# Two small memsets on GpSimd in front of each gather from the first expert table

## The chip, the core and the metric

The kernel runs on one core of a Trainium2 chip. The metric is device time in microseconds of one execution, the median over several runs. A profile is one further execution, recorded by the hardware profiler; its times are microseconds from the span's start.

## The reference, cut to what matters

Two transformer blocks over 256 tokens of width 1024. The change lies in the first block's feed-forward part, which looks up experts token by token:

```
def token_block(xt):                      # 128 tokens, width 1024
    q = (xt @ wq).reshape(128, 8, 2, 128)
    s = einsum('thcd,hckd->thck', q, sub_keys)
    top_s, top_i = top_k(s, 16)
    cand = top_s[:, :, 0, :, None] + top_s[:, :, 1, None, :]
    best_s, best_c = top_k(cand.reshape(128, 8, 256), 16)
    expert = i1 * 128 + i2                # one of 16384 rows, from top_i and best_c
    w = softmax(best_s)
    act = gelu(einsum('thkd,td->thk', u[expert], xt))
    return einsum('thk,thkd->td', w * act, v[expert])
```

Each token has 8 heads with 16 experts each, so 128 rows of `u` and 128 rows of `v`. Around it stand two mixers before, a gated embedding after, and a whole second block with two further feed-forward parts. All is float32.

## The kernel before, in words

The five engines each run their own program, written out by hand, and meet at semaphores. The 256 tokens are two tiles of 128, one token a partition. The expert work of a tile is cut in four units of two heads; there are eight units (`UNITS`), each with 32 rows a token (`UROWS`). One gather is an indirect DMA that brings one row of 1024 floats to each of 128 partitions, for one place of one unit. So there are 256 gathers from the first table (`gather_u`, line 3289, the gather itself at 3294) and 256 from the second (`gather_v`, line 3297, the gather at 3305). GpSimd issues them all on one queue.

Order on GpSimd: first the 32 gathers of unit 0 from the first table. Then for every unit `u` and place `b` one gather of unit `u + 1` from the first table, and one of unit `u` from the second (lines 3312 to 3322), so the two tables take turns; the last unit has value gathers only.

Where rows go and what frees a place: first-table rows go to eight places in `arena` (`GATHER_SLOTS`). VectorE multiplies each with its token and sums it up (line 2823, `products`), which counts up `u_used`; a gather waits until the row eight places before it is used. Value rows go to twelve places (`VALUE_SLOTS`) in `mixed`, `reset`, `aTm`, `proj`, `wX` and the weight ring. TensorE multiplies a value row with a diagonal matrix of 128 weights, in four matmuls at line 1352, and counts up `v_pe_used`; in the last unit VectorE takes most rows (line 2852). ScalarE makes the diagonals (line 2054) in eight places. A value gather waits until its place's former row is used.

In between VectorE selects the experts of the units to come (lines 2768 to 2816: best of keys, best of sums, `route`), which gives the indices for the gathers.

After the gathers GpSimd clears `aTm` and `reset`, which were value places, for the second block: it waits for the finished sum (`h_ready`), sets `aTm` to 0, `reset` to 1 and, behind a wait for that, every 64th element of `reset` to 0. The semaphore `blanked` counts these memsets, together with one of `rows` at the very start (line 3242). VectorE waits for its last value in `chunk_decays` (line 2419), a long way behind.

Of the kernel before, what the change touches and what calls it, by code (L numbers as in the profile page):

```python
# [23 lines left out]
P = 128  # L24
# [19 lines left out]
UNITS = PH // HPAIR * TT  # L44
UROWS = HPAIR * TOPK
# [251 lines left out]
def two_blocks(nc, a, consts, out):  # L297

    with ExitStack() as ctx:
        def sb(name, shape, dt=F32):  # L300
            return ctx.enter_context(nc.sbuf_tensor(name, shape, dt))
# [60 lines left out]
        gates = sb("gates", [P, TT, 24])  # L362
        routes = sb("routes", [P, UNITS * UROWS], U32)
        dots = sb("dots", [P, UNITS * UROWS])
        gatew = sb("gatew", [P, UNITS * UROWS])
        ps = ctx.enter_context(nc.psum_tensor("ps", [P, 8, 512], F32))

# [6 lines left out]
        def block(i, n=1):  # L374
            return arena[:, i:i + n, :].rearrange("p a n -> p (a n)")

        def grid(ap, b, c):
            return ap.rearrange("p (b c) -> p b c", b=b, c=c)
# [5 lines left out]
        def pair(turn):  # L384
            return psf[:, turn * 1024:(turn + 1) * 1024]
# [25 lines left out]
        def raw_scores(u):  # L411
# [16 lines left out]
        gain_in, ident_in, consts_in, first_in, blanked, rows_in, w1_in, small_in, keys_in = map(sem, (  # L428
            "gain_in", "ident_in", "consts_in", "first_in", "blanked", "rows_in", "w1_in", "small_in", "keys_in"))
# [91 lines left out]
        def slot(i, of=ring):  # L521

            at, side, _, _ = RING_PLACE[i]
            return of[:, at, 2048 * side:4096]
# [104 lines left out]
        def read_out(i):  # L629

            turn_, used = PLAN[i]
            return pair_read[turn_], used[turn_] + 1
# [17 lines left out]
        def root_over(heads):  # L650

            return root_row[:].unsqueeze(1).broadcast_to((P, heads, T))
# [5 lines left out]
        def _(sp):  # L658
            for tt in range(TT):
                sp.dma_start(h[:, tt, :], a["x"][0, tt * P:(tt + 1) * P, :]).then_inc(x_in[tt], 16)  # L660
            for i, (name, c) in enumerate(CHUNKS):
# [5 lines left out]
                if (name, c) == ("peer_wq", 1):  # L667
# [6 lines left out]
                    sp.wait_ge(tile_turned, 2 * TILE_TURNS.index(("out1", 1)) + 2)  # L674
                    sp.dma_start(mixed[:].rearrange("p a (k n) -> p (a k) n", k=2), early[:, 4:8, :]).then_inc(beside_loaded, 16)
                at, _, _, free = RING_PLACE[i]
                if free:
                    sp.wait_ge(chunk_done, free)
# [22 lines left out]
        def _(pe):  # L701
# [126 lines left out]
            def split_unit(i, half, steps, last_step, tiles=None):  # L828

                j = MIX_AT[i, half]  # L830
                _, lo, hi = mix_weights(j)
                turn_name = [m for m in MIX_TURNS if MIX_FIRST[m] <= i][-1]
                pe.wait_ge(mix_hi, scalar_casts(j))
# [1425 lines left out]
        def _(dve):  # L2259
# [128 lines left out]
            def mix_split(j):  # L2388

                w, lo, hi = mix_weights(j)  # L2390
                if MIX_HOME[j][0] == "proj":
                    w, lo = (x.rearrange("p (t k) n -> p t k n", t=TT) for x in (w, lo))
                if j in VECTOR_CASTS:
                    dve.wait_ge(*loaded(MIX_UNITS[j][0]))
                    before = [j_ for j_ in range(j) if MIX_HOME[j_] == MIX_HOME[j]]
                    dve.wait_ge(*(mix_free(before[-1]) if before else (qk_turned, 8)))
                    link(v.tensor_copy(hi, w))
                else:
                    dve.wait_ge(mix_hi, scalar_casts(j))
                v.tensor_tensor(lo, w, hi.bitcast(F32), ALU.subtract).then_inc(mix_lo, 1)  # L2400
# [15 lines left out]
            def chunk_decays():  # L2416

                dve.wait_ge(cl_log, 2)
                dve.wait_ge(blanked, 3)
                v.tensor_tensor_scan(block(4), reset[:], block(3), 0.0, ALU.mult, ALU.add).then_inc(cl_diff, 1)  # L2420
                mix_split(odd + 6)
                dve.wait_ge(chunk_done, i1 + 3)
                v.tensor_tensor(grid(block(2), HH, T), grid(pair(PLAN[i1 + 2][0]), HH, T), root_over(HH), ALU.mult)\
                    .then_inc(pair_read[PLAN[i1 + 2][0]], 1)
                mix_split(odd + 7)
                dve.wait_ge(cl_exp, 3)
                for n in (1, 2):
                    dve.wait_ge(*read_out(i1 + n))
                tails_of_chunks()
                v.tensor_tensor(block(7), block(7), block(2), ALU.mult)  # L2430
                v.tensor_tensor(block(3), block(3), block(0), ALU.mult)
                keys_of_chunks(1)

            def tails_of_chunks():

                cum = grid(block(4), HH * NCH, CH)
                end = cum[:, :, CH - 1:CH].broadcast_to((P, HH * NCH, CH))
                v.tensor_tensor(grid(block(5), HH * NCH, CH), end, cum, ALU.subtract).then_inc(cl_diff, 1)

            def keys_of_chunks(n):  # L2440

                dve.wait_ge(cl_exp, 2 * n + 2)
                v.tensor_tensor(block(1), block(1), block(2), ALU.mult).then_inc(cl_ready, 1)
# [753 lines left out]
            dve.wait_ge(cl_log, 2)  # L3197
            link(v.scalar_tensor_tensor(block(3), block(5), -1.0 / 16.0, block(6), ALU.mult, ALU.add))
            chunk_decays()
            for j in (8, 9, 10):  # L3200
                mix_split(odd + j)
# [14 lines left out]
            for half_ in range(2):  # L3216
# [6 lines left out]
                at = slice(512 * half_, 512 * half_ + 512)  # L3223
# [16 lines left out]
        def _(pool):  # L3240
# [44 lines left out]
            def route_of(u, b):  # L3285

                return bass.IndirectOffsetOnAxis(ap=routes[:, u * UROWS + b:u * UROWS + b + 1], axis=0)

            def gather_u(u, b):

                n = u * UROWS + b
                if n >= GATHER_SLOTS:
                    pool.wait_ge(u_used, n - GATHER_SLOTS + 1)
                pool.indirect_dma_start(arena[:, b % GATHER_SLOTS, :], None, a["peer_u"][0], route_of(u, b))\  # L3294
                    .then_inc(u_landed[b % GATHER_SLOTS], 16)

            def gather_v(u, b):

                held = rows_in_slot(u, b)
                if held:  # L3300
                    if v_on_pe(*held[-1]):
                        pool.wait_ge(v_pe_used, pe_rows_before(*held[-1]) + 1)
                    else:
                        pool.wait_ge(v_dve_used, vec_rows_before(*held[-1]) + 1)
                pool.indirect_dma_start(v_slots[value_slot(u, b)], None, a["peer_v"][0], route_of(u, b))\  # L3305
                    .then_inc(v_landed[value_slot(u, b)], 16)

            pool.wait_ge(idx_ready, 1)
            for b in range(UROWS):
                gather_u(0, b)  # L3310
            pool.wait_ge(chunk_done, CHUNK_AT["peer_wq"] + 3)
            for u in range(UNITS):
                if u + 1 < UNITS:
                    pool.wait_ge(idx_ready, u + 2)
                for b in range(UROWS):
                    if u + 1 < UNITS:
                        gather_u(u + 1, b)
                    if (u, b) == (0, len(query_rows)):
                        pool.wait_ge(sk_done, UNITS - TT)
                    if (u, b) == (0, len(query_rows) + 1):  # L3320
                        pool.wait_ge(sk_done, UNITS)
                    gather_v(u, b)
            pool.wait_ge(h_ready, 3)
            pool.memset(aTm[:], 0.0)
            pool.memset(reset[:], 1.0).then_inc(blanked, 1)
            pool.wait_ge(blanked, 2)
            pool.memset(grid(reset[:], HH * NCH, CH)[:, :, 0], 0.0).then_inc(blanked, 1)


# [17 lines left out]
```

## Time and profile before

| | |
|---|---|
| median of 3 runs | 1531.95 us (1530.49 to 1537.11) |
| span of the profiled execution | 1607.1 us; the page gives no other time of it |
| TensorE matmul busy | 1394.8 us, 87% of the span |
| VectorE busy | 1048.3 us, 65% |
| ScalarE busy | 587.4 us, 37% |
| GpSimd busy | 516.5 us, 32% |
| gathers' queue (q0) | 272.63 MB, 45.0% of 16 engines' span |
| mean granted TensorE clock | 0.940 |

The page is read from the top: busy time of each engine, then 40 slices of the span, then the chain of waits that ended last. "Busy" for GpSimd is its own instructions, a gather's issue among them; the transfer itself runs later, on the DMA engines, and shows as DMA share and GB/s. A share can show as slightly over 1. In a timeline each line is one instruction or a run of like ones: start, duration, engine, line, operation, tiles, and in brackets the idle time of the engine before it with what ended it. "issue" means that the profile shows nothing that was waited for; "remote" that a semaphore ended the wait but its source is not known.

### The profile page before, as it was taken

How to read it: one execution, taken by the hardware profiler on the slowest of the kernel's cores; microseconds unless marked ns; L12 is line 12 of the kernel's file. 1: busy time of each engine (PE TensorE's matmuls, PEld its weight loads, DVE VectorE, ACT ScalarE, POOL GpSimd, SP SyncE). 2: the span in 40 equal slices, each digit the busy share in tenths (PEclk: the TensorE clock that was granted, in tenths of full speed). 3: DMA queues.
4: the chain of work that ended last, by engine and by line, in shares of the span. 5: the costliest groups of instructions: out<-in, count | busy, mean ns of one | idle time of the engine just before them, and what ended most of it. 6: DMA issues, size and time to landing. Idle time of an engine off the chain costs nothing.

```text
span 1607.1 us, 16314 instructions
## 1 busy us (share of the span) xinstructions
PE 1394.8 (87%) x5950; PEld 935.5 (58%) x5950; DVE 1048.3 (65%) x1860; ACT 587.4 (37%) x908; POOL 516.5 (32%) x554
## 2 busy tenths in 40 slices
PE   8999967876876678777777779999999999999998
PEld 7965666322332223222233337888888898688887
DVE  4646679555656556655646567677898466679873
ACT  4553221221111111111112316874665356456652
POOL 4000046666666666666667750000000000000000
PEclk9999998988988988987788899999999999999999
DMA  9532379899999999999999995424565464355642
GB/s 301 189 105 92 111 299 400 313 353 370 361 383 358 361 366 361 371 373 374 355 367 378 365 349 198 158 105 157 160 207 185 157 210 158 105 179 188 208 166 99
DMA packets 162751, 413.69 MB, mean 257 GB/s; under 512 B 11249, under 2 KB 57579, under 8 KB 162544
## 3 DMA queue, kind: packets, MB, share of 16 engines
q0 software_dynamic: 75664, 272.63, 45.0%
q1 hardware_dynamic: 86832, 139.94, 25.6%
q8 instruction: 48, 0.79, 0.2%
q14 instruction: 31, 0.25, 0.0%
q10 hardware_dynamic: 176, 0.07, 0.0%
HBM read 411.56 MB, written 1.05 MB: 257 GB/s over the span
## 4 chain that ended last, share of the span: by engine, by line
PE 66%; issue 12%; POOL 6%; DMA 5%; DVE 4%; another core or an unknown queue 3%; ACT 3%; DVEq 0%; SPq 0%; ACTq 0%
PE ps L1352 19%; PE ps L1516 9%; PE ps L1536 7%; PE ps L854 7%; PE ps L1524 5%; POOL arena L3294 3%; DMA ring<-in_peer_v,routes 2%; PE ps L1211 1%; PE ps L1507 1%; PE ps L1255 1%; PE ps L1239 1%; POOL ring L3305 1%; PE ps L1269 1%; PE ps L1279 1%
## 5 line engine op out<-in xcount | busy, mean ns | idle before, releaser
L2823 DVE SCALAR_TENSOR_TENSOR arena<-arena,ps 128x1024 f32<-128x1024 f32 x256 | 306.2, 1219 | 197.7 <-DMA arena<-in_peer_u,routes 155.4
L3294 POOL DMA_INDIRECT arena<-in_peer_u,routes x256 | 247.4, 966 | 116.7 <-issue 73.7
L2054 ACT ACTIVATE state<-cst,gatew 128x128 f32<-128x128 f32 x236 | 86.0, 396 | 476.2 <-remote 206.1
L1352 PE MATMUL ps<-ring,state 128*128 128x512 f32 x308 | 167.5, 676 | 80.0 <-issue 70.4
L2386 DVE TENSOR_TENSOR w_lo<-ring,w_hi 128x2048 fp32r<-128x2048 f32 x66 | 151.0, 2290 | 71.8 <-ACT w_hi L2201 71.8
L1352 PEld LDWEIGHTS ps<-ring,state 128*128 128x128 f32 x308 | 60.4, 210 | 177.5 <-issue 177.0
L1516 PE MATMUL ps<-x_both,w_hi 128*128 128x512 f32 x640 | 160.3, 393 | 0.0
L2201 ACT ACTIVATE w_hi<-ring 128x2048 fp32r<-128x2048 f32 x66 | 125.9, 1911 | 68.2 <-PE ps L1536 49.8
L1352 PE MATMUL ps<-mixed,state 128*128 128x512 f32 x156 | 95.7, 759 | 41.5 <-issue 30.9
L1516 PEld LDWEIGHTS ps<-x_both,w_hi 128*128 128x128 f32 x640 | 115.2, 189 | 20.5
L1352 PE MATMUL ps<-wX,state 128*128 128x512 f32 x156 | 81.6, 665 | 26.5 <-issue 24.9
L1352 PEld LDWEIGHTS ps<-mixed,state 128*128 128x128 f32 x156 | 36.5, 245 | 100.6 <-issue 84.9
L3305 POOL DMA_INDIRECT ring<-in_peer_v,routes x84 | 81.5, 970 | 39.5 <-issue 21.1
L1524 PEld LDWEIGHTS ps<-x_both,w_lo 128*128 128x128 f32 x640 | 87.2, 191 | 6.4 <-DVE w_lo L2386 0.3
L1524 PE MATMUL ps<-x_both,w_lo 128*128 128x256 f32 x640 | 89.3, 283 | 0.0
L1352 PE MATMUL ps<-proj,state 128*128 128x512 f32 x160 | 78.7, 615 | 7.4 <-DMA proj<-in_peer_v,routes 4.0
L1352 PEld LDWEIGHTS ps<-wX,state 128*128 128x128 f32 x156 | 31.3, 208 | 72.1 <-issue 71.8
L1352 PEld LDWEIGHTS ps<-proj,state 128*128 128x128 f32 x160 | 30.9, 199 | 51.9 <-issue 47.9
L854 PE MATMUL ps<-lo_ring,m_hi 128*128 128x512 f32 x208 | 56.6, 396 | 0.0
L1536 PE MATMUL ps<-w_lo,g_hi 128*128 128x512 f32 x176 | 54.5, 391 | 0.0
L1536 PE MATMUL ps<-w_hi,g_hi 128*128 128x512 f32 x176 | 54.4, 390 | 0.0
L1536 PE MATMUL ps<-w_hi,g_lo 128*128 128x512 f32 x176 | 54.2, 390 | 0.0
(547 smaller groups left out, 2516.9 us busy)
## 6 DMA issues: line engine op xcount, KB each, us to landing
ring<-in_ffn_w_up SPq DMA_DIRECT2D x22, 2048.0 KB
ring<-in_ffn_w_down SPq DMA_DIRECT2D x10, 2048.0 KB
ring<-in_even_w_in SPq DMA_DIRECT2D x7, 2048.0 KB
ring<-in_w_in SPq DMA_DIRECT2D x6, 2048.0 KB
ring<-in_odd_w_in SPq DMA_DIRECT2D x6, 2048.0 KB
ring<-in_peer_wq SPq DMA_DIRECT2D x3, 2048.0 KB
ring<-in_w_out SPq DMA_DIRECT2D x2, 2048.0 KB
arena<-in_peer_u,routes POOLq DMA_INDIRECT x256
```

The lines of the kernel that those rows point to most:

```text
L854: last = mm(o, x_[:, k_, tile * P:(tile + 1) * P], row_of(w, k), start=(step == k_ == 0), stop=(ends and k_ == KD - 1), skip_group_check=True)
L1211: last = mm(ps[:, b, T * j:T * (j + 1)], (lo_ if step == 2 else hi_)[:, k, j * P:(j + 1) * P], in_row(x_, k), start=(step == k == 0), stop ...
L1352: last = mm(ps[:, 4 + 2 * (u // PAIR_UNITS) + half_, :], diags[n % DIAGS], v_slots[value_slot(u, b)][:, 512 * half_:512 * half_ + 512], st ...
L1516: mm(ps[:, 4 * (c % 2) + 2 * u + f, :], hi[:, k, f * P:(f + 1) * P], x_both[:, :, k, :], start=(k == 0), stop=(k == KD - 1), skip_group_ch ...
L1524: last = mm(ps[:, 4 * (c % 2) + 2 * u + f, 0:T], lo[:, k, f * P:(f + 1) * P], x_hi[:, k, :], start=False, stop=(k == KD - 1), skip_group_c ...
L1536: last = mm(ps[:, 4 + 2 * tt + half_, :], g_[:, 2 * c + k, tt * P:(tt + 1) * P], w[:, k, 512 * half_:512 * half_ + 512], start=(c == k == ...
L2054: do(diags[n % DIAGS], ident, ACT.Copy, scale=gatew[:, u * UROWS + b:u * UROWS + b + 1]).then_inc(diag_ready, 1)
L2201: do(w_hi[j % 2][:], w, ACT.Copy).then_inc(hi_ready, 1)
L2386: v.tensor_tensor(w_lo[j % 2][:], w, w_hi[j % 2][:].bitcast(F32), ALU.subtract).then_inc(lo_ready, 1)
L2823: v.scalar_tensor_tensor(row, row, 1.0, token_tile(u // PAIR_UNITS), ALU.mult, ALU.mult, accum_out=dots[:, b:b + 1]).then_inc(u_used, 1)
L3294: pool.indirect_dma_start(arena[:, b % GATHER_SLOTS, :], None, a["peer_u"][0], route_of(u, b))\
L3305: pool.indirect_dma_start(v_slots[value_slot(u, b)], None, a["peer_v"][0], route_of(u, b))\
```

## The change

In front of each gather from the first table GpSimd sets two places of 32 partitions by one element to zero, in a new tile `paces` that nothing reads. Each of the 512 memsets has a place of its own: gathers alternate between the lower and the upper 64 partitions, and every second gather goes on by one column. Value gathers have none in front. The very last memset counts up `blanked`; the later waits on that semaphore move up by one, and GpSimd waits for it in front of clearing `aTm`.

```diff
+        paces = sb("paces", [P, UNITS * UROWS // 2])
...
-                dve.wait_ge(blanked, 3)
+                dve.wait_ge(blanked, 4)
...
             def gather_u(u, b):
 
                 n = u * UROWS + b
+                for part in range(2):
+                    at = 64 * (n % 2) + 32 * part
+                    pace = pool.memset(paces[at:at + 32, n // 2:n // 2 + 1], 0.0)
+                if n + 1 == UNITS * UROWS:
+                    pace.then_inc(blanked, 1)
                 if n >= GATHER_SLOTS:
                     pool.wait_ge(u_used, n - GATHER_SLOTS + 1)
                 pool.indirect_dma_start(arena[:, b % GATHER_SLOTS, :], None, a["peer_u"][0], route_of(u, b))\
...
             pool.wait_ge(h_ready, 3)
+            pool.wait_ge(blanked, 2)
             pool.memset(aTm[:], 0.0)
             pool.memset(reset[:], 1.0).then_inc(blanked, 1)
-            pool.wait_ge(blanked, 2)
+            pool.wait_ge(blanked, 3)
             pool.memset(grid(reset[:], HH * NCH, CH)[:, :, 0], 0.0).then_inc(blanked, 1)
```

## Rows read from the trace of the kernel before

**Rows 1.** Stages: us, busy of PE, PEld, DVE, ACT, POOL; clock, DMA share, GB/s.

```profile
200.00:289.00 89.00, 64.88 (x386) 58.69 (x384) 71.78 (x185) 15.81 (x30) 42.11 (x44) 0.88 0.85 329
289.00:960.00 671.00, 500.77 (x1003) 200.54 (x1004) 387.69 (x846) 122.04 (x290) 450.48 (x469) 0.87 0.96 365
960.00:1115.00 155.00, 150.50 (x758) 123.15 (x757) 114.51 (x171) 102.85 (x132) 1.97 (x3) 1.00 0.44 154
...
1315.00:1607.00 292.00, 286.68 (x1553) 241.46 (x1551) 208.14 (x229) 148.47 (x155) 0.00 (x0) 1.00 0.48 163
```

**Rows 2.** Windows, GpSimd's gathers alone: line 3294 first, then line 3305.

```profile
289.00:960.00 671.00, 209.95 (x218) 0.87 0.96 365
...
289.00:960.00 671.00, 240.53 (x251) 0.87 0.96 365
```

**Rows 3.** Timeline of GpSimd: start, duration, instruction, idle time before it.

```profile
266.09 0.94 POOL L3294 DMA_INDIRECT arena<-in_peer_u,routes  x1 [2.73 <-remote]
...
278.51 0.94 POOL L3294 DMA_INDIRECT arena<-in_peer_u,routes  x1 [0.30 <-issue]
288.99 0.94 POOL L3305 DMA_INDIRECT wX<-in_peer_v,routes  x1 [9.54 <-PE ps L1291]
```

**Rows 4.** Windows of 20 us: one in which GpSimd never waits.

```profile
640.00:660.00 20.00, 14.86 (x32) 5.40 (x31) 12.03 (x35) 1.31 (x4) 15.12 (x17) 1.00 1.03 412
```

**Rows 5.** Windows of 2 us: a stall, and the two behind it.

```profile
484.00:486.00 2.00, 0.00 (x0) 0.00 (x0) 0.00 (x0) 0.00 (x0) 0.04 (x1) 1.00 1.03 410
...
488.00:490.00 2.00, 0.70 (x1) 0.50 (x2) 1.15 (x7) 1.14 (x2) 0.93 (x1) 0.50 0.51 203
490.00:492.00 2.00, 2.00 (x3) 0.68 (x2) 1.97 (x5) 1.96 (x7) 1.44 (x2) 0.50 0.63 154
```

**Rows 6.** Timeline of all engines over the same stall.

```profile
481.18 0.07 DVE L2772 MATCH_VALUE_LOAD state<-k2tok,proj 128x8 f32 x1
...
482.44 0.28 DVE L2772 MATCH_REPLACE8 state<-k2tok,proj 128x128 f32<-128x128 f32 x1 [1.18 <-issue]
483.11 0.94 POOL L3294 DMA_INDIRECT arena<-in_peer_u,routes  x1 [0.30 <-issue]
488.78 0.49 DVE L2775 MAX8 k2tok<-state 128x8 f32<-128x128 f32 x2 [6.05 <-remote]
488.84 0.40 ACT L2054 ACTIVATE state<-cst,gatew 128x128 f32<-128x128 f32 x1 [8.01 <-remote]
489.02 0.93 POOL L3305 DMA_INDIRECT aTm<-in_peer_v,routes  x1 [4.97 <-remote]
```

**Rows 7.** Chain of waits about the end of the gathers: start, us, what.

```profile
956.87 6.79 DMA aTm<-in_peer_v,routes
...
967.07 7.56 PE ps L854 x32
```

**Rows 8.** Timeline of GpSimd: memsets at the start and behind the gathers.

```profile
0.24 0.10 POOL L3335 MEMSET const-float32-0.0<- 128x1 f32 x1 [0.24 <-issue]
0.28 0.10 POOL L3335 MEMSET const-float32-1.0<- 128x1 f32 x1
0.31 0.10 POOL L3335 MEMSET const-bfloat16-1.0<- 128x1 bf16 x1
0.34 0.10 POOL L3335 MEMSET const-uint8-127<- 128x1 uint8 x1
...
1.68 0.71 POOL L3248 DMA_DIRECT2D mixed<-in_hg_out_norm  x1 [0.31 <-POOL mixed L3242]
...
967.31 0.95 POOL L3325 MEMSET reset<- 128x1024 f32 x1
968.32 0.13 POOL L3327 MEMSET reset<- 128x16 f32 x1
```

**Rows 9.** Groups of GpSimd's instructions: busy us, mean ns, idle before.

```profile
L3324 POOL MEMSET aTm<- 128x1024 f32 x1 | 1.0, 953 | 8.6 <-DVE h L2862 8.6
...
L3327 POOL MEMSET reset<- 128x16 f32 x1 | 0.1, 129 | 0.1
...
L3335 POOL MEMSET const-float32-0.0<- 128x1 f32 x1 | 0.1, 98 | 0.2 <-issue 0.2
```

## The prediction

> **What bounds the kernel now.** I read the busy time by stage first, because the change touches one stage only. In [rows 1] the gathers run from 200 to 960 us. After them TensorE is busy for 150.5 of 155 and 286.7 of the last 292 us, so those stages are bound by TensorE and nothing on GpSimd reaches them. From 289 to 960 us no compute engine is full: TensorE has 500.8 of 671 us, VectorE 387.7, ScalarE 122.0. GpSimd has 450.5 and the DMA share is 0.96. What sets this stage is the stream of gathers: 218 from the first table and 251 from the second [rows 2].
>
> Next the stream in order of time. When nothing holds GpSimd it issues a gather every 1.242 us, ten of them from 266.09 to 278.51: 0.94 busy and 0.30 idle that the profile lays to "issue" [rows 3]. A gather moves 128 rows of 4 KB, 524,288 bytes, so this is 422 GB/s. A stretch at that pace shows 412 GB/s at a DMA share of 1.03 [rows 4]. When GpSimd stops and the queue drains, the engines move 410 GB/s [rows 5]: 1.279 us a gather. So two bounds stand 3% apart, the issue (1.242) and the transfers (1.279).
>
> But the stage needs 671/469 = 1.431 us a gather, more than either. The difference sits in stalls like that of [rows 6]. ScalarE stands still from 480.8, VectorE from 482.7 and GpSimd from 484.1, all to about 489 us, and the transfers go on at 410 GB/s [rows 5]. The reader should look at VectorE at 482.44: it stood 1.18 us between the two halves of one match_replace, with no semaphore between them ("issue"), and then 6.05 us in front of a step that waits for VectorE alone. This is no late landing.
>
> Now the times. The span is 1607.1 us; the median of the plain runs is 1531.95, that is 75.2 us less. The page gives no other time of the profiled execution, and I take the span for it. At full pace the 469 gathers need 469 x 1.242 = 582.5 us. From the first at 288.99 [rows 3] to the end of the last at 956.87 + 0.94 [rows 7] they took 668.8: an excess of 86.3 us. No other stage has 75 us to give, since TensorE is nearly full there. So I read the stalls as mostly an effect of being traced: a plain run has 668.8 - 75.2 = 593.6 us for its gathers, 1.266 us each, between the two bounds, and only 593.6 - 582.5 = 11.1 us of slack over GpSimd's own pace. This is the step on which the forecast rests.
>
> **The change part by part.** Added: two memsets of 32 partitions by one element before each of 256 gathers, 512 instructions on GpSimd. They stand ahead of the wait on `u_used`, so where that wait holds they run inside it at no cost. Behind them on GpSimd stand the gather itself, and then the value gather of the same turn; VectorE's products wait for the first, TensorE for the second.
>
> In the first stage they cost nothing: GpSimd is busy 42.1 of 89 us there [rows 1], and the stage waits for routes and products on VectorE. 38 of the 256 gathers lie there.
>
> For the other 218 the trace has no memset of this size between two gathers, so I bound it. Lowest: nothing, if the pair runs inside the 0.30 us that is idle anyhow. The kernel's first four memsets, of one element, start 0.24, 0.28, 0.31 and 0.34 us into the span, some 0.033 us apart [rows 8], and last 0.098 each [rows 9]. By the spacing alone a pair costs 2 x 0.033 = 0.066 us. If the gather must wait for the end of the second, it costs 0.033 + 0.098 = 0.13. One after the other they cost 2 x 0.098 = 0.20. Highest: each behaves like the 16-element memset of line 3327 that waits for its forerunner, 0.129 busy [rows 9] and 0.06 idle before it (the one of line 3325 ended at 967.31 + 0.95 = 968.26, it started at 968.32 [rows 8]), so 0.38 the pair. I take 0.13, by the rows of the nearest size, and because the DMA behind the memset of line 3242 keeps its 0.31 us of idle time [rows 8], the same as a gather behind a gather [rows 3]: the gap seems to belong to the DMA, and the memsets come on top.
>
> The Trainium skill (Perfetto Trace Analysis, section GPSIMD Engine Instruction) calls the shown duration of a GpSimd instruction unreliable and wants the spacing of starts instead. By it the pair would cost the 0.066 us of the rows above, 14.4 us in all and 3 beyond the slack, and the time would be 1535. No row here has the spacing of a gather behind such a memset, so the trace does not decide.
>
> Sum: 218 x 0.13 = 28.3 us on GpSimd's stream, less 11.1 us of slack, is 17.2 us. It reaches the end in full: the chain of waits goes from the last value gather through its landing to TensorE's next stage [rows 7]. 1531.95 + 17.2 = 1549. On the profiled execution I expect less, for a slower stream leaves the transfers less of a queue: the stalls there may shrink.
>
> Costed at nothing: the new tile `paces` (nothing reads it), the semaphore step of the last memset (the wait for 2 on `blanked` comes after a wait for the finished sum, 8.6 us of idle time [rows 9]), and the thresholds of 3 and 4. The cover of the last is gone only if that sum came before the last memset, which it can't, as the sum needs the values behind it.
>
> **The rivals.**
>
> No change. Either the pair runs inside the 0.30 us, or the transfers bind in plain runs and GpSimd has to wait for free places anyway. For it: 1.266 us a gather is nearer to 1.279 than to 1.242, and at 1.279 a turn of two gathers leaves 2 x 0.037 = 0.074 us, enough for a pair at 0.066. Against it: 0.13 is more than that. Time 1532, up to 1538. The Trainium skill (DMA: Bandwidth & Descriptors, section Where 436 GB/s comes from) puts the limit of one core's share of HBM at some 358 GB/s when the neighbour streams as well; a gather would then take 1.46 us and hide the memsets wholly, 1532 again. The 412 GB/s in [rows 4] and 410 in [rows 5] contradict that here.
>
> Faster. The stalls are no effect of the tracing: a queue that is fed at 422 GB/s and drains at 410 grows until everything stands still, and in plain runs too. The memsets lower the feed to 1,048,576 bytes in 2.48 + 0.13 = 2.61 us, 402 GB/s, below what drains, and the queue never fills. For it: after a stall the DMA engines run half empty ([rows 5]: 203 and 154 GB/s) until GpSimd has refilled them. Against it: there would have to be 75 us elsewhere by which plain runs are shorter, and I find no place. Price: if stalls worth half of the 86.3 us stood in plain runs, dropping them gives back 43 and the memsets take 28: 1517; it decides as soon as more than 28 us of such stalls are in a plain run. In the extreme, with all 86.3 in plain runs, 1532 - 86 + 28 = 1474.
>
> Costlier. The memsets don't overlap: at 0.20 the pair costs 43.6 - 11.1 = 32 us, 1564; at 0.38, 82.8 - 11.1 = 72 us, 1604.
>
> **How the numbers follow.** Forecast (0.13, 1541 to 1560): 0.38. Costlier: 0.12. No change: 0.27. Faster: 0.23. Half a per cent, 7.7 us, is about what a measurement of this kernel can tell from no change. Slower by more than that: 0.38 + 0.12 = 0.50; within: 0.27; faster: 0.23. The range goes from 1512, which holds the half-stalled form of the faster case, to 1566, which holds the costlier one at 0.20; the ends beyond are left out. The likeliest case alone has 1541 to 1560.
>
> **What would show it.** In the profile of the changed kernel a turn of two gathers without a wait should last 2.61 us, not 2.48: 2.48 means the pair is hidden, 2.55 the spacing price, 2.7 and more the costlier case. If the faster case holds, the stalls of several engines at once between 289 and 960 us are gone and the plain time falls too; if they are an effect of tracing, the span shrinks and the plain time does not. The stages after 960 us must keep their lengths. The prediction is wrong if the plain time falls below 1524 or if the turn is not longer.

## The result, and the profile after

The changed kernel takes 1540.57 us (median of 5 runs, 1538.8 to 1541.65), the kernel before 1530.91 in the same session (5 runs, 1530.49 to 1537.11): a ratio of 1.0059, with a 95% interval of 1.0048 to 1.0071. It is slower by 9.7 us. The forecast was 1549, slower by 17: the direction held, and the forecast size is nearly double the measured one.

The profiled execution of the changed kernel has a span of 1539.0 us and a time of 1540.77, so the time is the span plus 1.8. By that measure the trace of before on which the forecast rests (span 1607.1, clock 0.940) shows an unusually slow execution: the timed runs of before have spans near 1529. A second profile of before, the first experiment below, has one of 1528.8, and what follows compares with that one.

Busy time by stage of the changed kernel, which answers to [rows 1] (us; PE, PEld, DVE, ACT, POOL; clock, DMA share, GB/s):

```profile
260.00:890.00 630.00, 476.54 (x1026) 174.60 (x1024) 409.74 (x903) 126.64 (x292) 501.82 (x926) 1.00 1.02 400
...
898.00:1055.00 157.00, 154.73 (x811) 129.10 (x810) 115.47 (x180) 105.23 (x139) 1.98 (x3) 1.00 0.44 151
...
1260.00:1539.00 279.00, 273.55 (x1453) 228.86 (x1451) 198.63 (x219) 140.26 (x149) 0.00 (x0) 1.00 0.47 159
```

GpSimd is now busy for 501.8 of 630 us, and the stages behind are bound by TensorE as before. GpSimd's groups, with busy us, mean ns and the idle time before them, show 512 memsets that are busy 91 ns each, 46.6 us in all:

```profile
L3300 POOL DMA_INDIRECT arena<-in_peer_u,routes x256 | 249.3, 974 | 51.1 <-DVE arena L2824 13.9 <-issue 0.2
L3295 POOL MEMSET paces<- 32x1 f32 x512 | 46.6, 91 | 35.3 <-DVE routes L2817 15.4
```

Busy time is not the price. GpSimd's timeline shows that:

```profile
266.01 0.94 POOL L3311 DMA_INDIRECT reset<-in_peer_v,routes  x1 [0.30 <-issue]
266.99 0.22 POOL L3295 MEMSET paces<- 32x1 f32 x2
267.35 0.93 POOL L3300 DMA_INDIRECT arena<-in_peer_u,routes  x1
268.59 0.94 POOL L3311 DMA_INDIRECT aTm<-in_peer_v,routes  x1 [0.31 <-issue]
```

The value gather ends at 266.95. The pair starts 0.04 later, lasts 0.22, and the next gather starts 0.14 behind its end. That makes 0.40 between the two gathers where the kernel before has 0.30 [rows 3]. So a part of the old gap now holds the memsets, and a turn of two gathers is longer by about 0.10: 2.58 here, from 266.01 to 268.59. The median over the stage is 2.585, against 2.484 in the second profile of before.

The end of the gathers and the clearing behind it, as in [rows 7, 9], in GpSimd's timeline of the changed kernel:

```profile
888.93 0.93 POOL L3311 DMA_INDIRECT aTm<-in_peer_v,routes  x1 [0.31 <-PE ps L1353]
898.25 0.96 POOL L3331 MEMSET aTm<- 128x1024 f32 x1 [8.39 <-DVE h L2863]
```

The last gather ends at 889.86, and 8.39 us later the finished sum is there. From 898.25 to the end of the span are 640.75 us.

### The profile page after: what moved, and what is told of

Same layout as the page of the kernel before. It is cut to its first block, busy times and chain, and to the rows that moved or that the text cites. A ratio compares the mean times of both kernels' runs of the same rounds, so it can differ in the third digit from the quotient of the medians.

```text
span 1539.0 us, 16821 instructions
## 1 busy us (share of the span) xinstructions
PE 1362.3 (89%) x5950; PEld 901.1 (59%) x5950; DVE 1050.9 (68%) x1860; ACT 589.9 (38%) x908; POOL 563.8 (37%) x1066
## 4 chain that ended last, share of the span: by engine, by line
PE 51%; POOL 19%; DMA 11%; DVE 9%; issue 7%; ACT 3%; DVEq 0%; ACTq 0%; SPq 0%
PE ps L1517 10%; POOL arena L3300 9%; PE ps L1537 8%; PE ps L855 8%; DMA arena<-in_peer_u,routes 6%; PE ps L1525 5%; PE ps L1353 5%; POOL ring L3311 3%; DMA ring<-in_peer_v,routes 2%; DVE arena L2824 2%; POOL proj L3311 2%; POOL paces L3295 2%; POOL wX L3311 2%; PE ps L1212 1%; PE ps L1508 1%
## 5 line engine op out<-in xcount | busy, mean ns | idle before, releaser
L2824 DVE SCALAR_TENSOR_TENSOR arena<-arena,ps 128x1024 f32<-128x1024 f32 x256 | 309.4, 1221 | 209.6 <-DMA arena<-in_peer_u,routes 208.0
L1353 PE MATMUL ps<-ring,state 128*128 128x512 f32 x308 | 150.0, 610 | 48.2 <-ACT state L2055 24.4
L1353 PEld LDWEIGHTS ps<-ring,state 128*128 128x128 f32 x308 | 52.5, 189 | 142.9 <-ACT state L2055 71.7
L1353 PE MATMUL ps<-mixed,state 128*128 128x512 f32 x156 | 77.3, 621 | 27.0 <-ACT state L2055 14.2
L1353 PE MATMUL ps<-wX,state 128*128 128x512 f32 x156 | 76.2, 611 | 26.1 <-ACT state L2055 15.0
L3311 POOL DMA_INDIRECT ring<-in_peer_v,routes x84 | 79.7, 949 | 25.6 <-issue 22.5
L1353 PEld LDWEIGHTS ps<-proj,state 128*128 128x128 f32 x160 | 27.2, 189 | 76.6 <-issue 42.7
L1353 PEld LDWEIGHTS ps<-mixed,state 128*128 128x128 f32 x156 | 27.3, 193 | 75.0 <-issue 39.4
L1353 PEld LDWEIGHTS ps<-wX,state 128*128 128x128 f32 x156 | 26.4, 189 | 75.4 <-ACT state L2055 38.4
L3295 POOL MEMSET paces<- 32x1 f32 x512 | 46.6, 91 | 35.3 <-DVE routes L2817 15.4
```

The costliest lines, as they stand in the source:

```text
L1353: last = mm(ps[:, 4 + 2 * (u // PAIR_UNITS) + half_, :], diags[n % DIAGS], v_slots[value_slot(u, b)][:, 512 * half_:512 * half_ + 512], st ...
L2824: v.scalar_tensor_tensor(row, row, 1.0, token_tile(u // PAIR_UNITS), ALU.mult, ALU.mult, accum_out=dots[:, b:b + 1]).then_inc(u_used, 1)
L3295: pace = pool.memset(paces[at:at + 32, n // 2:n // 2 + 1], 0.0)
```

## The experiments

**The kernel before, profiled again (no edit).** It asks whether the stalls of [rows 6] belong to the kernel, to being traced, or to that one execution.

> The kernel before, unchanged, for a second profile beside its times. Theory A (the 1607 us span was a slow execution, not the plain one): this profile has a span near 1529 us, no freezes of several engines at once, and between the first value gather and the last GpSimd loses some 24 us to waits and long issues over its pace of 1.242 us a gather (the changed kernel lost 11.9 us there). Theory B (the prediction's: the profiler makes the stalls, plain runs don't have them): the span is again near 1600 us with freezes, while the timed runs stay near 1531.

Measured: 1530.75 us, ratio 0.9998 (0.9989 to 1.0006); the profiled execution has a span of 1528.8. Its page, stages, and all engines near the place of the former stall:

```profile
span 1528.8 us, 16314 instructions
```

```profile
259.00:877.00 618.00, 475.52 (x1027) 174.74 (x1026) 407.55 (x901) 126.63 (x292) 458.64 (x480) 1.00 1.03 408
...
888.00:1045.00 157.00, 154.48 (x809) 129.00 (x809) 115.40 (x180) 105.23 (x139) 1.82 (x3) 1.00 0.44 149
...
1250.00:1528.00 278.00, 273.34 (x1452) 228.63 (x1450) 198.61 (x219) 140.10 (x149) 0.00 (x0) 1.00 0.47 159
```

```profile
482.86 1.22 DVE L2823 SCALAR_TENSOR_TENSOR arena<-arena,ps 128x1024 f32<-128x1024 f32 x1 [1.33 <-DMA arena<-in_peer_u,routes]
483.18 0.94 POOL L3305 DMA_INDIRECT wX<-in_peer_v,routes  x1 [0.30 <-issue]
484.43 0.94 POOL L3294 DMA_INDIRECT arena<-in_peer_u,routes  x1 [0.30 <-DVE arena L2823]
```

This execution was traced just as the first was, and no engine stands still as in [rows 6]. In the profiles of the changed kernel and of the other experiments too, GpSimd waits over 0.31 us in this stage for nothing but the routes treated below. So the stalls are neither an effect of tracing nor part of a plain run; they came with that one execution, and what caused them there is open.

What bounds the stage in a plain run is in the same rows: 408 GB/s at a DMA share of 1.03, and VectorE waits for a landing. Two gathers, 1,048,576 bytes, take 2.56 us at 409 GB/s, while GpSimd can issue them in 2.484. So the queue is fed faster than it drains, and it grows until GpSimd has to wait for something else. That is not a free place: no wait for one lasts over 0.31 us, the gap that stands before any gather. It is the next unit's routes, as the rows further down show. The gathers (issue, count, median us to landing) of before and then of the changed kernel:

```profile
arena<-in_peer_u,routes POOLq DMA_INDIRECT x256, 12.0
```

```profile
arena<-in_peer_u,routes POOLq DMA_INDIRECT x256, 6.4
```

VectorE makes the next unit's routes among its products, and these wait for the landings. So in the second profile of before GpSimd waits for routes five times:

```profile
419.85 0.93 POOL L3294 DMA_INDIRECT arena<-in_peer_u,routes  x1 [1.15 <-DVE routes L2816]
...
502.55 0.94 POOL L3294 DMA_INDIRECT arena<-in_peer_u,routes  x1 [3.23 <-DVE routes L2816]
...
585.41 0.94 POOL L3294 DMA_INDIRECT arena<-in_peer_u,routes  x1 [3.22 <-DVE routes L2816]
...
669.23 0.94 POOL L3294 DMA_INDIRECT arena<-in_peer_u,routes  x1 [4.21 <-DVE routes L2816]
...
752.11 0.94 POOL L3294 DMA_INDIRECT arena<-in_peer_u,routes  x1 [2.82 <-DVE routes L2816]
```

Less the 0.30 that stands before any gather, they hold 13.1 us. The changed kernel has none in the stage. At the boundary that answers to 585.41 its gather has no wait before it, though its issue is long (1.56 instead of 0.94):

```profile
584.48 0.22 POOL L3295 MEMSET paces<- 32x1 f32 x2
584.85 1.56 POOL L3300 DMA_INDIRECT arena<-in_peer_u,routes  x1
586.72 0.94 POOL L3311 DMA_INDIRECT wX<-in_peer_v,routes  x1 [0.30 <-PE ps L1353]
```

This profile's stretches, for the sum further down, begin and end with these rows of GpSimd (the one at 271.84 is the gather that stood at 288.99 in [rows 3]):

```profile
259.41 0.94 POOL L3305 DMA_INDIRECT mixed<-in_peer_v,routes  x1 [0.30 <-issue]
...
271.84 0.94 POOL L3305 DMA_INDIRECT wX<-in_peer_v,routes  x1 [0.30 <-issue]
...
875.99 0.93 POOL L3305 DMA_INDIRECT aTm<-in_peer_v,routes  x1 [0.30 <-PE ps L1352]
...
887.85 0.95 POOL L3324 MEMSET aTm<- 128x1024 f32 x1 [10.92 <-DVE h L2862]
```

**One memset instead of two.**

```diff
-                for part in range(2):
+                for part in range(1):
```

> One memset instead of two in front of each first-table gather. Theory A (a memset lengthens GpSimd's stream, and part of it falls into waits that the transfers cause anyway): a turn of two gathers lasts some 2.54 us, 12 us over all turns, nearly all taken out of the waits: 1531 to 1535 us. Theory C (feeding slower than the queue drains, 2.56 us a turn, is what removes waits): a turn of 2.54 us is still too fast, no wait is removed, the price is paid in full: 1542 us.

Measured: 1530.82 us, ratio 1.0005 (0.9993 to 1.0017). A turn lasts 2.492 us, 0.008 over that of before:

```profile
401.50 0.94 POOL L3311 DMA_INDIRECT ring<-in_peer_v,routes  x1 [0.30 <-issue]
402.49 0.09 POOL L3295 MEMSET paces<- 32x1 f32 x1
402.75 0.94 POOL L3300 DMA_INDIRECT arena<-in_peer_u,routes  x1 [0.17 <-issue]
```

From the end of the value gather at 402.44 that is 0.05, 0.09 and 0.17, together 0.31: the first memset fits into the gap that was there anyway.

**Four memsets.** (`paces` has one column for each gather and two bytes an element.)

```diff
+        paces = sb("paces", [P, UNITS * UROWS], mybir.dt.bfloat16)
...
-                for part in range(2):
+                for part in range(4):
-                    pace = pool.memset(paces[at:at + 32, n // 2:n // 2 + 1], 0.0)
+                    pace = pool.memset(paces[32 * part:32 * part + 32, n:n + 1], 0.0)
```

> Four memsets (of 2-byte elements) instead of two in front of each first-table gather. Theory A: the turn lasts 2.69 us, all waits for transfers are gone by then, so every further memset is paid in full: 22 us more than with two, 1560 to 1565 us. Theory C the same. If memsets cost less the more there are (spacing of starts, 0.033 us each): 1550 to 1555 us.

Measured: 1605.46 us, ratio 1.0492 (1.0474 to 1.051), far above what was expected. A turn lasts 2.848 us, 0.364 over before:

```profile
400.08 0.93 POOL L3310 DMA_INDIRECT ring<-in_peer_v,routes  x1 [0.30 <-PE ps L1353]
401.05 0.49 POOL L3294 MEMSET paces<- 32x1 bf16 x4
401.68 0.94 POOL L3299 DMA_INDIRECT arena<-in_peer_u,routes  x1
```

The miss gives the price. One, two and four memsets cost 0.008, 0.101 and 0.364 us a turn. From two to four each costs (0.364 - 0.101)/2 = 0.13. At 0.13 each, two would cost 0.26 and four 0.52; both cost 0.16 less. So some 0.16 us run inside the old gap, which is why one is free, and each further one costs 0.13 in full. My expectation had spread the pair's 0.10 evenly over two, 0.05 each. That the four write 2-byte elements is not the reason: their starts stand 0.13 us apart, as those of the pairs do.

**The pair in front of each value gather instead.** (The block moves from `gather_u` into `gather_v`.)

```diff
             def gather_u(u, b):
-                for part in range(2):
-                    ...
             def gather_v(u, b):
+                for part in range(2):
+                    ...
```

> The two memsets stand in front of each value gather instead of each first-table gather. Theory A (only the length of the stream counts): the same turn of 2.585 us, and the last 32 value gathers pay too, 3 us: 1541 to 1545 us. A theory by which the place counts (the memsets run inside the wait in front of a first-table gather, which a value gather's wait does not give): 1550 us and more.

Measured: 1543.39 us, ratio 1.0083 (1.0067 to 1.0099), as expected.

```profile
402.93 0.22 POOL L3303 MEMSET paces<- 32x1 f32 x2
403.30 0.94 POOL L3312 DMA_INDIRECT proj<-in_peer_v,routes  x1
404.55 0.95 POOL L3295 DMA_INDIRECT arena<-in_peer_u,routes  x1 [0.30 <-issue]
405.54 0.22 POOL L3303 MEMSET paces<- 32x1 f32 x2
405.90 0.94 POOL L3312 DMA_INDIRECT ring<-in_peer_v,routes  x1
```

A turn is 2.60 here, from 403.30 to 405.90. The place doesn't matter; the length of the stream does. It costs a little more than the change, since all 256 value gathers lie in the stage (256 x 0.101 = 25.9 us) and only 223 of the others.

**Rows of 512 floats, without and with the pair.** Both gathers read their table as rows of 512 floats and bring the one with the expert's number, which is half a row and not that expert's; the other half of each place keeps what was there. So products and values are not the reference's. This takes the transfers out of the way: is GpSimd then the only bound?

```diff
-                pool.indirect_dma_start(arena[:, b % GATHER_SLOTS, :], None, a["peer_u"][0], route_of(u, b))
+                pool.indirect_dma_start(arena[:, b % GATHER_SLOTS, 0:512], None, half_rows("peer_u"), route_of(u, b))
```

(The value gather is edited in the same way.)

> The kernel before with gathers of half the bytes: 512 elements a row instead of 1024, the other half of each place keeps what was there (the looked-up rows are not the reference's). The count of gathers and everything else stays. Theory A (in the kernel before the transfers bind at 409 GB/s, 1.279 us a gather, and the queue is some nine gathers deep): now GpSimd binds at 1.242 us, the waits for transfers go, landings come 6 us or less after the issue instead of 12, and the time falls by some 11 to 18 us, to 1513 to 1520. Theory C (the waits come from something other than the bytes): 1528 to 1531.

> The changed kernel (two memsets in front of each first-table gather) with the same half rows. Theory A: nothing is left to hide the memsets, so the pair's price of 0.101 us is paid in all 224 turns: 20 to 25 us above the half-row kernel without memsets, not the 10 us that the change cost with full rows. Theory C: again 10 us.

Measured: 1521.39 us without the pair, ratio 0.9937 (0.9924 to 0.9951), and 1548.89 with it, 1.0101 (1.0083 to 1.012). Windows over the same 500 us, whole rows first (second profile of before), then half rows, then half rows with the pair:

```profile
300.00:800.00 500.00, 384.42 (x803) 136.00 (x801) 325.48 (x752) 96.80 (x231) 368.18 (x390) 1.00 1.03 409
```

```profile
300.00:800.00 500.00, 387.91 (x812) 138.53 (x812) 331.14 (x765) 103.61 (x243) 380.82 (x392) 1.00 0.72 206
```

```profile
300.00:800.00 500.00, 378.07 (x780) 134.34 (x779) 320.70 (x745) 94.74 (x225) 399.90 (x758) 0.99 0.71 199
```

With half the bytes the DMA share falls to 0.72, the landing comes 3.7 us after the issue, and yet the time falls by 9 us only: the issue, 1.251 us a gather here, stands 2% behind the transfers as the next bound. GpSimd never waits over 0.31 us in this stretch, so it is the bound. The stretch is shorter by 3.3 us only (614.2 from 617.5): the waits for routes are gone, but the pace is 0.009 above the 1.242 of [rows 3], and issues longer than 1.1 us take 15.7 us over 0.94 instead of 9.5. Another 4.9 us come behind the last gather, where the finished sum is there after 6.0 instead of 10.9. The first expectation missed by a little (1521.4 for 1513 to 1520), as it had counted neither the slower pace nor the longer issues.

Without a cover the pair costs more, as expected: a turn grows from 2.501 to 2.602 us, again by 0.101, and from the first value gather to the end of the last the stretch grows from 614.2 to 633.8 us. These 19.7 are 223 x 0.101 = 22.5, less 2.9 of shorter long issues. The first stage grows by 1.4, so it is 21.1 in all. The full time grew by 27.5, more than the 20 to 25 expected; the other 6.4 us arise ahead of the first gather, where the two programs don't differ:

```profile
40.00:80.00 40.00, 40.00 (x294) 35.86 (x294) 21.81 (x37) 18.63 (x20) 1.20 (x1) 0.86 0.46 158
...
207.30 0.22 POOL L3299 MEMSET paces<- 32x1 f32 x2 [15.43 <-DVE routes L2817]
```

In this execution of the kernel with half rows and the pair the granted clock between 40 and 80 us was 0.86, against 1.00 without the pair, and the first gather was issued at 207.7 instead of 201.3. Why is open; two of its five runs took 1543, some 6 us less than the rest. I count 21.1 as the price, not 27.5.

**The pair in every second turn.**

```diff
-                for part in range(2):
+                for part in range(2 * (n % 2)):
```

> Two memsets in front of every second first-table gather only. The price is half, 112 turns of 0.101 us, 11.3 us in all. Theory A: that is what the transfers hide (11 us): 1530 to 1534 us. Theory C (each pair is paid, 10 us for all of them): 1536 us.

Measured: 1530.61 us, ratio 0.9998 (0.9989 to 1.0007). Half the pairs cost 112 x 0.101 = 11.3 us of GpSimd's time, and the kernel's time doesn't change within its interval; the waits for routes fall from 13.1 to 3.2 us. The time from issue to landing falls from 12.0 to 9.6 us, so the queue is shorter, and the transfers go on as before, while in the changed kernel (second row) they fall to 402 GB/s:

```profile
300.00:800.00 500.00, 384.17 (x802) 136.29 (x803) 325.75 (x754) 96.84 (x231) 386.38 (x583) 1.00 1.03 409
```

```profile
300.00:800.00 500.00, 380.56 (x796) 134.71 (x794) 322.45 (x748) 96.82 (x231) 398.96 (x765) 1.00 1.02 402
```

**The pair in front of the first 32 gathers only.**

```diff
-                for part in range(2):
+                for part in range(2 if n < UROWS else 0):
-                if n + 1 == UNITS * UROWS:
+                if n + 1 == UROWS:
```

> Two memsets in front of the first 32 first-table gathers only, those issued before any value gather. The prediction costed them at nothing; in the profile of the changed kernel the first value gather starts 1.4 us later than in the second profile of the kernel before. Theory A: the transfers bind afterwards and the 1.4 us is not made up: 1531 to 1533 us. If they are hidden wholly: 1530.8.

Measured: 1531.36 us, ratio 1.0 (0.9991 to 1.0009).

```profile
257.98 0.22 POOL L3295 MEMSET paces<- 32x1 f32 x2
258.34 0.94 POOL L3300 DMA_INDIRECT arena<-in_peer_u,routes  x1
259.58 0.94 POOL L3300 DMA_INDIRECT arena<-in_peer_u,routes  x1 [0.30 <-issue]
260.83 0.94 POOL L3311 DMA_INDIRECT mixed<-in_peer_v,routes  x1 [0.30 <-issue]
...
888.82 0.96 POOL L3331 MEMSET aTm<- 128x1024 f32 x1 [9.76 <-DVE h L2863]
```

The first value gather comes at 260.83, as in the changed kernel, 1.4 us later than before (259.41). Whether the stage that follows makes this up the runs don't decide. The time lies within Theory A's range, 0.7 us over that of before in the same session (1530.64), but its interval holds no change as well. In the profile the finished sum comes at 888.82 instead of 887.85, so 1.0 of the 1.4 us is left there.

**The series read together.** "Turn" is what GpSimd needs for two gathers when it waits for nothing (for every second turn, the mean of both kinds); landing is the median from issue, and the waits for routes are those in the stage of both tables, each with the 0.30 that stands before any gather.

| memsets | turn, us | landing, us | waits for routes, us | time, us |
|---|---|---|---|---|
| none (before) | 2.484 | 12.0 | 14.6 (5) | 1530.75 |
| pair, first 32 gathers only | 2.484 | 11.7 | 13.2 (4) | 1531.36 |
| one | 2.492 | 11.5 | 10.6 (4) | 1530.82 |
| pair, every second turn | 2.535 | 9.6 | 3.8 (2) | 1530.61 |
| pair (the change) | 2.585 | 6.4 | none | 1540.57 |
| four | 2.848 | 5.8 | none | 1605.46 |

While the turn is under the 2.56 us of the transfers, what GpSimd spends on memsets comes out of its waits and the time stands still, to some 0.1%. Above 2.56 the waits are gone, and every further 0.1 us of the turn is some 25 us of the kernel (64.9 us for 0.263 from the pair to four, of which 4.6 arise ahead of the first value gather).

## Where the prediction was right, and where it was wrong

The sum, by the second profile of before (span 1528.8) and that of after (1539.0):

| stretch | before | after | change |
|---|---|---|---|
| to the first value gather's issue | 259.41 | 260.84 | +1.43 |
| from there to the end of the last gather's issue | 617.51 | 629.02 | +11.51 |
| from there to the finished sum (idle time before `aTm` is cleared) | 10.93 | 8.39 | -2.54 |
| the rest of the kernel | 640.95 | 640.75 | -0.20 |

That is 10.2 us in the spans, for 17.2 forecast. Of the 7.0 between them 5.8 are the price of the pair and 2.5 the shorter way behind the last gather; the first stage, costed at nothing, takes 1.4 the other way.

**The price of the pair: the step that failed.** I took 0.13 us for 218 gathers, 28.3. It measured 0.101 for the 223 that follow the first value gather, 22.5. The reading behind it was "the gap seems to belong to the DMA, and the memsets come on top". They come on top only in part: 0.16 us of them run in the gap. That one memset is free and four cost 0.364 shows it. 5.8 us of the error are here.

The Trainium skill (Perfetto Trace Analysis, section GPSIMD Engine Instruction) wants GpSimd's instructions timed by the spacing of their starts. I had weighed that rule with the spacing of the memsets at the program's start, 0.033 us [rows 8]. In the changed kernel a pair lasts 0.22 at 0.09 each, so its starts stand 0.13 apart, and 0.13 is what each further memset costs. For each further memset the rule agrees with the runs. For the pair it would give 0.26, and 0.101 was paid, as 0.16 runs in the gap; and the rows to which I applied it did not answer to this place.

**The slack: right in size, by luck.** I took 11.1 us over GpSimd's pace for a plain run, from the assumptions that the stalls were mostly an effect of being traced and that all 75.2 us of the difference lay in the gathers. Neither held. In the second profile the same 469 gathers take 605.1 us, from 271.84 to 876.92, which is 1.290 each and not 1.266; 17 us of the difference lay ahead of them, where I had found no room ("No other stage has 75 us to give"). From the first value gather on there are 479 gathers. At 1.242 us, less the last gap, they are 594.6, and they took 617.5: 22.9 over the pace, twice my slack. After it is 629.0 - 594.6 - 22.5 = 11.9. So 11.0 us were given back: the 13.1 us of waits for routes, none of which are left, less some 2 us more of long issues. There was twice as much over the pace as I thought, and half of it could not be given back; the two misses offset each other.

That half are issues that take over 1.1 us instead of 0.94: 11 of them before, 9.5 us over 0.94 in all, and 17 after, 11.7 us. Two of the largest in the changed kernel, with VectorE:

```profile
812.94 2.28 DVE L2401 TENSOR_TENSOR lo_ring<-ring,hi_proj 128x2048 fp32r<-128x2048 f32 x1
813.45 2.58 POOL L3300 DMA_INDIRECT arena<-in_peer_u,routes  x1
...
839.49 2.29 DVE L2401 TENSOR_TENSOR lo_ring<-ring,hi_state 128x2048 fp32r<-128x2048 f32 x1
839.80 2.79 POOL L3300 DMA_INDIRECT arena<-in_peer_u,routes  x1
```

Each of the 28 overlaps a TENSOR_TENSOR of VectorE and ends 0.81 us behind its end (here 815.22 and 816.03, 841.78 and 842.59). No gather of the stage that overlaps none takes over 0.96 us. That these instructions hold the issue is read from the two traces; it wasn't tried by an edit.

**Which bound holds.** The rival "no change" described the kernel before correctly in the main: transfers bind, 479 x 524,288 bytes at 409 GB/s take 614.0 of the 617.5 us. Only what GpSimd waits for was another, the routes and not free places. It named the spare time of a turn too, 0.074 us (2.56 - 2.484 = 0.076 here). Its condition failed by little: one memset fits and the pair, at 0.101, doesn't. Past that point GpSimd's stream is the bound, and its long issues, 11.9 us, are paid as well, where before the whole stretch took 3.5 us more than its transfers. By these sums the loss in the stage is 11.5 us and not 223 x (0.101 - 0.076) = 5.6.

The Trainium skill (DMA: Bandwidth & Descriptors, section Where 436 GB/s comes from) gives some 358 GB/s as the HBM limit of one core, half of what two have, and says that this side binds transfers between HBM and SBUF. The 409 GB/s that held through this stage lie above it, as the rows of the first trace did, so it doesn't bind this kernel on one core. With a neighbour that streams, the condition that the prediction named, no run here was made.

**The faster rival is refuted.** With one memset, or pairs in every second turn, the feed is slower and the landing earlier (11.5 and 9.6 us), but the time stays (0.9993 to 1.0017 and 0.9989 to 1.0007), for a plain run has no such stalls. What it has is 13.1 us of waits for routes, under the 28 that the rival named for a gain.

**Costed at nothing.** The first stage costs 1.4 us, not nothing: its last gathers follow each other at GpSimd's pace, with no wait for the pair to run in. In the changed kernel these 1.4 us count in full; with transfers as the bound behind them, in the last experiment, the runs don't tell. The new thresholds cost nothing (the rest of the kernel is the same within 0.2 us).

**Not foreseen.** With a landing 6.4 us after the issue instead of 12.0, the last rows come sooner behind the last issue: -2.5 us. My sum carried GpSimd's delay to the end "in full".

**The signs I named.** A turn should have lasted 2.61 and lasted 2.585, between the spacing price and mine. The later stages kept their lengths, as said. The span did shrink from that of the first trace, as I expected for the profiled execution; but the second profile of before shows that this says nothing about the memsets.

## What to carry to other kernels

Where two bounds lie 3% apart, ask how much a turn has to spare, and compare the added work with that: here 0.076 us covered a pair in every second turn, 0.051, and not one in each, 0.101, and past that point the whole stream of the new bound counts, its irregular delays too. Before durations are taken from a profiled execution, hold its span against the timed runs; one that is 5% longer shows another execution, whose stalls may not be in the kernel's time at all. The price of a small instruction is read from the start of one big instruction to the start of the next around it, not from its busy time and not from the same instruction elsewhere.

## What the runs showed of the hardware, unexpected

- A memset of 32 x 1 elements between two indirect gathers on GpSimd is shown with 0.09 us and costs 0.13, but the first 0.16 us of such work in front of a gather are free: 0.008, 0.101 and 0.364 us for one, two and four.
- A slower issue shortened the queue before it slowed the transfers: landing 12.0, 9.6 and 6.4 us after the issue, at 409, 409 and 402 GB/s.
- Halving the bytes of each gather left GpSimd's pace as it was (1.251 against 1.242 us) and gave 0.6% of the time.
- A gather's issue that overlaps a TENSOR_TENSOR of VectorE can last up to 3.0 us instead of 0.94: in the second profile of before and in that of after each of the 28 issues over 1.1 us ended 0.81 us behind the end of such an instruction.
